# A hybrid SSM and neighbourhood-attention layer in four overlapped blocks, with attention's second product by halves of the array

## The chip, the cores and the metric

The kernel runs on the 8 cores of one Trainium2 chip. Core c computes the half s = c % 2 of the tokens of batch entry c // 2, with no exchange between cores. The metric is device time in microseconds of the slowest core. Kernel before: 2593.72 us, median of 3 runs (2592.48 to 2594.52).

## The reference

One layer over x of shape (4, 8192, 1024). Cut to what is computed:

```python
hn = rms_norm(h, norm_pre)
u_s, z_s, q, k, v, z_n = split(hn @ w_in)          # six times 512 columns
y_s = s5_bidirectional(u_s, ...)                   # 32 groups of 16 channels, 64 complex states
y_s = gelu(y_s)
y_s = y_s * sigmoid(y_s @ w_glu + b_glu) * silu(z_s)
y_n = neighborhood_attention_2d(q, k, v, na_rpb) * silu(z_n)   # 8 heads of 64, window 8 x 16
mix = concatenate([y_s, y_n]) @ w_out
h = h + rms_norm(mix, norm_post)
e = rms_norm(p @ w_ple, ple_norm)
out = h + sigmoid(h @ w_ple_gate) * e
```

A state runs over all 8192 tokens in each direction. So a core computes u for both halves, and the forward state over both, but outputs for its own 4096 tokens only. The grid of attention is 128 rows of 64 tokens.

## The kernel before, in words

`build` runs seven phases, each an `nc.Block` of its own, so that no engine enters a phase before all have left the last.

`phase_a` takes 64 tiles of 128 tokens in token order. ScalarE squares a tile and sums it (L223), GpSimd makes the reciprocal root (L209, L211, one column each), ScalarE scales (L225), TensorE transposes eight pieces (L248), VectorE evicts them times the gain (L289), and TensorE multiplies by `wu` (L262) for u and, in the own half, z. After 8 tiles `Tt` is transposed again into `U` (L274, L316).

`phase_params` computes powers of the discretised A and the matrices `BfS`, `CfS`, `T8` on VectorE, by a helper that waits for each instruction before the next (L397). `phase_r1` builds seven scaled copies of a pattern per group and direction (`JM`, L542), multiplies them with `BfS` (L590) and these with `U` (L606): the states' inputs `Zs`. `phase_scan` is the recurrence over 128 blocks of 64 tokens, five to six small VectorE instructions per step (L631, L647). `phase_r2` builds `MMb` (L737), `C64`, `Tz` and the outputs y. `phase_s` applies GELU, the GLU and z.

`phase_n` does the rest in one schedule written out by hand: iteration i goes from -10 to 34 and is cut into eight slots, one per head. A slot holds the scores of one head for the 128 queries of tile R (five products with 64 rows, L1250), ScalarE's exp (L1137, L1143), VectorE's product with the exponential of the bias table (L1372), and the second product of the head three slots back, five matmuls with 65 columns of values (L1265). The 65th column holds twos and gives the sum of the weights, so VectorE inverts 4 columns for four heads at once (L1385). Between the slots stand the projections of tile i + 6 or i + 7, the output product of tile i - 1 (L1314) and the gate of tile i - 2 (L1302).

The order of all that is the order in which the programs of the engines are written; `Banks` gives each product a PSUM bank and two semaphores, `full` and `free`:

```python
for i in range(-10, 35):
    slot(i, 0)
    slot(i, 1)
...
q.matmul(B.f32(k)[:, (hh % 4) * 65:(hh % 4) * 65 + 65], lhsT=PT[hh % 4][:, n, :],
         rhs=V[:, sg3 * 4 + pt, hh, :], start=(n == 0), stop=(n == len(info) - 1))
...
e.settle(q.reciprocal(out=rd, in_=pv[:, :, 64]))
```

## Time and profile before

| What | us |
|---|---|
| runs of the kernel before, median (lowest, highest) | 2593.72 (2592.48, 2594.52) |
| profiled execution, span of its slowest core, 3 | 2615.7 |
| its other cores | 2577.3 to 2610.6 |
| TensorE busy on core 3 | 1522.2 (58%) |
| VectorE busy | 1443.5 (55%) |
| ScalarE busy | 1009.8 (39%) |
| GpSimd busy | 186.8 (7%) |
| DMA | 128.29 MB, mean 49 GB/s |

The page has one time for the profiled execution, its span from the first to the last instruction of its slowest core; it lies 22 us over the median of the runs. Busy time of TensorE counts matmuls from issue to modelled end, which overlap. Shares are of the whole span. The phases differ, so the windows of each phase are the first thing to read.

### The profile page before, as it was taken

Reading aid. Unit: us, or ns where it says so; the run is one execution under the profiler, and the core shown is the slowest. Engines: PE = TensorE matmul, PEld = TensorE weight load, DVE = VectorE, ACT = ScalarE, POOL = GpSimd, SP = SyncE. Lnnn points to the kernel's source line nnn. Section 1 sums busy time; section 2 is a strip of 40 time slices with the busy share of each in tenths; the row PEclk is TensorE's granted clock in tenths of the full one; section 3 lists DMA queues with packets and bytes.
Section 4 is the critical chain, followed back from the end, with each engine's and each line's share of the span. In section 5 each row is a group of like instructions: output and inputs, shape, how many; then the busy total and the mean of one; then the engine's idle time right before and its main releaser. Section 6 shows DMA issues by size and latency. Waiting matters only on the chain. (4 is left out here: it accounts for less than half of the span.)

```text
span 2615.7 us, 35623 instructions; the slowest of 8 cores (2577.3 to 2615.7 us)
## 1 busy us (share of the span) xinstructions
PE 1522.2 (58%) x11040; PEld 868.0 (33%) x11040; DVE 1443.5 (55%) x2645; ACT 1009.8 (39%) x1939; POOL 186.8 (7%) x435
## 2 busy tenths in 40 slices
PE   3899900004810004655656328888888888898735
PEld 2444400003710003444522114444444444444422
DVE  3665469788976665555523214454545545554533
ACT  5654210102511333333332125465655546564534
POOL 2211000000000000000000220010101001000010
PEclk9777755556965557777755559778787887878767
DMA  6433010000000000000021392111112111111150
GB/s 169 148 119 129 33 38 0 17 0 1 3 1 1 0 10 8 1 1 1 1 57 42 88 169 87 47 59 58 71 51 76 57 57 60 57 50 41 53 79 24
DMA packets 59365, 128.29 MB, mean 49 GB/s; under 512 B 20400, under 2 KB 37296, under 8 KB 53808
## 3 DMA queue, kind: packets, MB, share of 16 engines
q1 hardware_dynamic: 29968, 93.75, 10.8%
q0 software_dynamic: 29216, 32.28, 6.3%
q8 instruction: 95, 1.56, 0.2%
q14 instruction: 86, 0.70, 0.1%
HBM read 115.30 MB, written 25.17 MB: 54 GB/s over the span
## 5 line engine op out<-in xcount | busy, mean ns | idle before, releaser
L753 PE MATMUL ps<-sb_CfS,sb_MMb 128*128 128x128 bf16 x448 | 47.4, 264 | 382.6 <-DVE sb_MMb L737 341.8
L1250 PE MATMUL ps<-sb_QT,sb_KT 64*128 64x128 bf16 x1264 | 166.6, 264 | 149.9 <-ACT sb_PT L1143 96.0
L262 PE MATMUL ps<-sb_wu,sb_hnT 128*128 128x512 bf16 x768 | 214.5, 441 | 0.0
L1372 DVE TENSOR_TENSOR sb_PT<-sb_PT,sb_tab 128x640 bf16<-128x640 bf16 (+1 forms) x256 | 121.9, 484 | 142.0 <-ACT sb_PT L1143 96.0
L1137 ACT ACTIVATE sb_PT<-ps 128x512 bf16<-128x512 f32 x256 | 151.9, 594 | 111.2 <-PE ps L1250 111.2
L1250 PEld LDWEIGHTS ps<-sb_QT,sb_KT 64*128 64x128 bf16 x1264 | 94.8, 112 | 231.6 <-issue 224.2
L753 PEld LDWEIGHTS ps<-sb_CfS,sb_MMb 128*128 128x128 bf16 x448 | 34.9, 117 | 389.4 <-issue 389.4
L1302 PE MATMUL ps<-sb_wgate,sb_h1T 128*128 128x512 bf16 x512 | 160.3, 483 | 1.2 <-DVE sb_h1T L1411 1.2
L389 PE MATMUL ps<-sb_CpS,sb_BnS 128*128 128x128 bf16 x64 | 7.1, 311 | 260.4 <-DVEq L490 260.4
L1355 PE MATMUL ps<-sb_hnTg,sb_wq 128*128 128x512 bf16 (+1 forms) x544 | 119.7, 380 | 21.0 <-DVE sb_V L1476 21.0
L1340 PE MATMUL ps<-sb_wq,sb_hnTg 128*128 128x512 bf16 x528 | 124.5, 390 | 0.0
L1314 PE MATMUL ps<-sb_wout,sb_mixT 128*128 128x512 bf16 x512 | 118.5, 386 | 0.0
L1441 DVE SCALAR_TENSOR_TENSOR sb_et<-sb_sg,sb_et 128x1024 f32<-128x1024 bf16 x32 | 39.2, 1225 | 142.6 <-ACT sb_sg L1177 142.6
L262 PEld LDWEIGHTS ps<-sb_wu,sb_hnT 128*128 128x128 bf16 x768 | 82.1, 110 | 102.8 <-issue 99.9
L289 DVE TENSOR_TENSOR sb_hnT<-ps,sb_npre 128x1024 bf16<-128x1024 bf16 x64 | 78.1, 1220 | 47.3 <-PE ps L248 47.2
L1265 PE MATMUL ps<-sb_V,sb_PT 128*128 128x65 bf16 x1264 | 103.0, 225 | 1.1 <-DVE sb_PT L1372 0.6
L225 ACT ACTIVATE sb_xs<-sb_xin,sb_rs 128x1024 bf16<-128x1024 f32 x64 | 73.5, 1148 | 73.9 <-POOL sb_rs L211 73.9
L697 DVE CAST sb_C<-ps 128x384 bf16<-128x384 f32 x64 | 35.7, 558 | 109.3 <-PE ps L753 109.3
L695 ACT ACTIVATE sb_C<-ps 128x512 bf16<-128x512 f32 x64 | 43.1, 673 | 136.7 <-PE ps L753 136.7
L389 PEld LDWEIGHTS ps<-sb_CpS,sb_BnS 128*128 128x128 bf16 x64 | 6.7, 146 | 260.9 <-issue 260.9
L1302 PEld LDWEIGHTS ps<-sb_wgate,sb_h1T 128*128 128x128 bf16 x512 | 60.3, 123 | 87.2 <-issue 60.0
L874 PE MATMUL ps<-sb_wglu,sb_ygT 128*128 128x512 bf16 x128 | 59.7, 620 | 49.6 <-DVE sb_ygT L914 47.3
(200 smaller groups left out, 3557.9 us busy)
## 6 DMA issues: line engine op xcount, KB each, us to landing
sb_xin<-x_all SPq DMA_DIRECT2D x32, 1024.0 KB, 5.6
sb_xinN<-x_all SPq DMA_DIRECT2D x34, 512.0 KB, 4.9
sb_xr<-x_all SPq DMA_DIRECT2D x32, 512.0 KB, 3.4
out<-sb_et POOLq DMA_DIRECT2D x32, 512.0 KB, 3.0
zs_d<-sb_zst SPq DMA_DIRECT2D x4, 1024.0 KB, 4.0
sb_zsl<-zs_d SPq DMA_DIRECT2D x4, 1024.0 KB, 5.6
mix_d<-sb_mixs SPq DMA_DIRECT2D x4, 1024.0 KB, 4.8
sb_wq<-w_in POOLq DMA_DIRECT2D x32, 128.0 KB, 16.2
```

Source lines behind the costliest of these rows:

```text
L225: q.activation(out=xs[s % 2][:], in_=xt, func=AF.Copy, scale=rs[:, s:s + 1]).then_inc(s_xs, 1)
L262: ins = q.matmul(B.f32(k), lhsT=hnT[hb][:, kt, j, :], rhs=wu[:, kt, c0:c0 + 512], start=(kt == 0), stop=(kt == 7))
L289: B.emptied(k, q.tensor_tensor(out=hnT[(s // 8) % 2][:, :, s % 8, :], in0=pT, in1=npre[:].unsqueeze(2).broadcast_to([128, 8, 128]), op=ALU ...
L753: ins = q.matmul(B.f32(k)[:, xx * 128:(xx + 1) * 128], lhsT=MMb[d][:, a + xx, :], rhs=CfS[:, d * 32 + t, :], start=True, stop=True)
L1137: ins = q.activation(out=PT[h % 4][:, 0:n4, :], in_=B.f32(k)[:, 0:n4 * 128].rearrange("p (a b) -> p a b", a=n4), func=AF.Exp)
L1250: ins = q.matmul(B.f32(k)[:, (n % 4) * 128:(n % 4 + 1) * 128], lhsT=KT[lo:lo + 64, hp, sg3 * 512 + pt * 128:sg3 * 512 + (pt + 1) * 128], r ...
L1265: ins = q.matmul(B.f32(k)[:, (hh % 4) * 65:(hh % 4) * 65 + 65], lhsT=PT[hh % 4][:, n, :], rhs=V[:, sg3 * 4 + pt, hh, :], start=(n == 0), s ...
L1302: ins = q.matmul(B.f32(k), lhsT=h1T[:, kt, :], rhs=wgate[:, kt, half * 512:(half + 1) * 512], start=(kt == 0), stop=(kt == 7))
L1314: ins = q.matmul(B.f32(k), lhsT=mixT[:, kt, :], rhs=wout[:, kt, half * 512:(half + 1) * 512], start=(kt == 0), stop=(kt == 7))
L1340: ins = q.matmul(B.f32(k), lhsT=hT[:, kt, cols], rhs=wq[:, kt, w0:w0 + 512], start=(kt == 0), stop=(kt == 7))
L1355: ins = q.matmul(B.f32(k)[:, 0:512 - x0], lhsT=wq[:, kt, w0 + ct * 128:w0 + (ct + 1) * 128], rhs=hT[:, kt, x0:512], start=(kt == 0), stop= ...
L1372: q.tensor_tensor(out=PT[h % 4][:, 0:n, :], in0=PT[h % 4][:, 0:n, :], in1=tab[:, h * 5:h * 5 + n, :], op=ALU.mult).then_inc(s["prob"], 1)
```

## The change

The whole program is replaced. Four blocks take the place of seven phases, tokens are laid out differently, and inputs come from the host as transposed tiles of 512 tokens (`xs`, `xn`, `xo`, `pT`), so no phase transposes x.

- `block_u`, 16 tiles alternating between the halves: x is loaded transposed and cast to bf16, u and z are products of weights (scaled by the gain) with x itself, and the scale per token is applied at the eviction. The mean of squares comes from a product with a matrix of 1/D. The parameters' powers and the B and C matrices are computed between evictions; u and the matrices go to DRAM.
- `block_m`, 17 rounds of two groups: B, C and T products, states by `tensor_tensor_scan` after a rotation (`twist`, `scan`, `untwist`), outputs y; and eight units of the k, v, q and z_n projections per round. GpSimd builds `MM`, normalises x in place and computes the angles.
- `block_a`, attention by strips: a query block is 8 rows of 64 tokens, an item is a pair of heads and a strip of 24 or 32 columns, with two blocks of 128 keys. 144 items, 36 groups of four.
- `block_t`, GLU, output, norm, gate, 32 tiles of 128 tokens.

In attention's second product the two heads of a pair go to the two column halves of the array, and their values fill one bank; the sums of weights come from 64 columns of twos, which fill another bank with the sum repeated over 64 partitions per head. The core of the diff, with what the prediction speaks of:

```diff
-            for n, (sg3, pt) in enumerate(info):
-                ins = q.matmul(B.f32(k)[:, (hh % 4) * 65:(hh % 4) * 65 + 65], lhsT=PT[hh % 4][:, n, :],
-                               rhs=V[:, sg3 * 4 + pt, hh, :], start=(n == 0), stop=(n == len(info) - 1))
...
+            def weighted(n):
+                i, hp, s, w, nb = item(n)
+                m = n // 4
...
+                if n % 4 == 0:
+                    e.wait_ge(s_mix, m - 1)
+                e.wait_ge(s_prob, n + 1)
+                nq = NC8[s] * w
+                ps = B.two[2 + m % 2]
+                for kb in range(nb):
+                    for bank in range(2):
+                        for h in range(2):
+                            rows = slice(64 * h, 64 * h + 64)
+                            v = Vb[(i + kb) % 3][:, s, hp, :]
+                            lhsT = v[:, 64:128] if bank else v[:, 128 * h:128 * h + 64]
+                            x0 = (h * nb + kb) * nq
+                            o0 = 512 * bank + C0[s] * w
+                            c7 = 2 * w if s == 3 and kb == 0 else nq
+                            ins = q.matmul(ps[rows, o0:o0 + c7], lhsT=lhsT, rhs=E[n % 4][:, x0:x0 + c7],
+                                           start=(n % 4 == 0 and kb == 0), stop=(n % 4 == 3 and kb == nb - 1 and c7 == nq))
...
+            def reciprocals(m):
+                n = 256 if m // 4 in (0, 8) else 512
+                ps = B.two[2 + m % 2]
+                e.wait_ge(s_pv, 4 * m + 4)
+                e.wait_ge(s_mix, m - 1)
+                q.reciprocal(out=rd[m % 2][:, 0:n], in_=ps[:, 512:512 + n]).then_inc(s_rec, 1)
...
+            for n in range(NI + 4):
+                if n < NI:
+                    prob(n)
+                if n >= 6 and n % 4 == 2:
+                    reciprocals((n - 6) // 4)
+                if n >= 7 and n % 4 == 3:
+                    gated((n - 7) // 4)
```

GpSimd multiplies the reciprocals by z_n between the two (`block_a`'s `pool_prog`), then `gated` multiplies the values by that. From `block_m`, the scan, the normalisation and a round of TensorE:

```diff
+            def scan(k):
...
+                        e.settle(q.tensor_tensor_scan(out=R[:, ri, dst], data0=P.rho[:, d, k:k + 1].broadcast_to([128, n]),
+                                                      data1=wr[:, ri, src], initial=0.0, op0=ALU.mult, op1=ALU.add))
...
+        def normed(e, q, i):
...
+                q.tensor_tensor(out=xs, in0=xs, in1=P.rsn[:, i + 1, :].unsqueeze(1).broadcast_to([128, 4, 512]),
+                                op=ALU.mult).then_inc(s_hn, 1)
...
+                if k < 16:
+                    states(k)
+                for dg in range(4):
+                    if k < 16:
+                        kk = ("T", k, dg)
+                        B.wait_read(e, ("C", k, dg))
+                        B.wait_empty(e, kk)
+                        q.matmul(B.f32(kk)[:, 0:128], lhsT=m[:, 0, dg, :], rhs=C[:, dg, 4, :], start=True, stop=True)
+                        B.filled(kk, q.matmul(B.f32(kk)[:, 128:512], lhsT=m[:, 0, dg, :],
+                                              rhs=C[:, dg, 0:3, :].rearrange("p a b -> p (a b)"), start=True, stop=True))
+                    if dg % 2:
+                        unit(8 * k + 4 + dg // 2)
```

And from `block_u`, VectorE's eviction, with the parameter work between the tiles, and GpSimd's last step:

```diff
+                B.emptied(k, q.tensor_tensor(out=dst[:, 2 * h:2 * h + 2, :],
+                                             in0=B.pair(k).rearrange("p (a b) -> p a b", a=2),
+                                             in1=rs_of(s).unsqueeze(1).broadcast_to([128, 2, 512]), op=ALU.mult))
...
+                if s in (1, 2):
+                    powers(s - 1)
+                if s == 4:
+                    coefs(0)
+                if s == 9:
+                    coefs(1)
+                if s in d_chunk:
+                    bchunk(d_chunk[s])
...
+            for i in range(8):
+                q.tensor_copy(out=P.rsn[:, 1 + i, :].rearrange("p (c r j) -> p c r j", c=8, r=8),
+                              in_=rs[:].rearrange("p j (c r) -> p c r j", c=8)[:, :, 8 * i:8 * i + 8, :])
```

How the instructions of VectorE stand in attention, before: slots of `phase_n` in the middle of the program (`sb_PT` the weights of a head, `sb_rden` the reciprocals, `sb_h`, `sb_et` the tail's tiles).

```order
L1411 COPY sb_h1T<-ps 128x1024
L1372 TENSOR_TENSOR sb_PT<-sb_PT,sb_tab 128x640
L1385 RECIPROCAL sb_rden<-ps 128x4
L1386 TENSOR_TENSOR sb_wt<-sb_zn,sb_rden 128x256
L1391 TENSOR_TENSOR sb_mixt<-ps,sb_wt 128x256
L1394 ISA
L1372 TENSOR_TENSOR sb_PT<-sb_PT,sb_tab 128x640
L1422 TENSOR_TENSOR sb_hnTg<-ps,sb_npre 128x8x128
L1372 TENSOR_TENSOR sb_PT<-sb_PT,sb_tab 128x640
L1433 COPY sb_pT<-ps 128x256
L1372 TENSOR_TENSOR sb_PT<-sb_PT,sb_tab 128x640
L1441 SCALAR_TENSOR_TENSOR sb_et<-sb_sg,sb_et 128x1024
```

Now, in `block_a` (`sb_E` the weights of two heads, `sb_x` the table, `sb_rd` the reciprocals):

```order
L1352 TENSOR_TENSOR sb_E<-sb_E,sb_x 128x768
L1366 TENSOR_TENSOR sb_mixn<-ps,sb_rd 128x64x8
L1352 TENSOR_TENSOR sb_E<-sb_E,sb_x 128x768
L1352 TENSOR_TENSOR sb_E<-sb_E,sb_x 128x1024 x2
L1359 RECIPROCAL sb_rd<-ps 128x512
L1352 TENSOR_TENSOR sb_E<-sb_E,sb_x 128x768
L1366 TENSOR_TENSOR sb_mixn<-ps,sb_rd 128x64x8
```

The reciprocal went from 4 columns to 512, and it and the gating stand alone among the products with the table; the output's work is in another block.

TensorE in a round of `block_m` (`sb_x` x, `sb_wn` a weight, `sb_Ub` u, `sb_Bs`, `sb_Cs`, `sb_Ts` the round's matrices, `sb_ST` the states):

```order
L950 MATMUL ps<-sb_Ub,sb_Bs 64x256 x4
L953 MATMUL ps<-sb_Ub,sb_Bs 64x128 x4
L1015 MATMUL ps<-sb_Cs,sb_mt 128x128
L1016 MATMUL ps<-sb_Cs,sb_mt 128x384
L1015 MATMUL ps<-sb_Cs,sb_mt 128x128
L1016 MATMUL ps<-sb_Cs,sb_mt 128x384
L934 MATMUL ps<-sb_x,sb_wn 128x512 x8
L1015 MATMUL ps<-sb_Cs,sb_mt 128x128
```

Projections of 8 matmuls with 512 columns now stand between the small products of the SSM, which before had phases of their own.

GpSimd in the same block (`sb_MM` the scaled patterns, `sb_rsn` the scale per token, `sb_ya`, `sb_yb` angles):

```order
L799 TENSOR_TENSOR sb_MM<-sb_cst,sb_sc 128x512 x4
L811 TENSOR_TENSOR sb_x<-sb_x,sb_rsn 128x2048 x2
L821 TENSOR_SCALAR sb_ya<-sb_cst,sb_fr 128x256
L821 TENSOR_SCALAR sb_ya<-sb_cst,sb_fr 128x128
L822 CAST sb_yn<-sb_ya 128x384
L823 CAST sb_yb<-sb_yn 128x384
L824 TENSOR_TENSOR sb_ya<-sb_ya,sb_yb 128x384
```

Such wide instructions are new on GpSimd, which before had single columns and DMA issues.

## Rows read from the trace of the kernel before

**Rows 1.** Windows, core 3, one per phase: stretch, length, busy time by engine, PEclk, DMA, GB/s.

```profile
0.00:336.00 336.00, 269.00 (x1536) 138.20 (x1536) 178.32 (x192) 161.09 (x225) 52.46 (x142) 0.83 0.38 120
336.00:627.00 291.00, 7.18 (x65) 6.74 (x66) 234.63 (x348) 14.85 (x12) 0.00 (x0) 0.51 0.03 9
627.00:732.00 105.00, 94.00 (x1536) 79.15 (x1536) 101.38 (x127) 60.59 (x193) 0.00 (x0) 0.97 0.01 2
732.00:982.00 250.00, 0.00 (x0) 0.00 (x0) 165.36 (x706) 50.80 (x129) 0.00 (x0) 0.51 0.02 4
982.00:1306.00 324.00, 188.57 (x1888) 147.71 (x1888) 177.91 (x208) 107.03 (x145) 0.00 (x0) 0.75 0.01 2
1306.00:1486.00 180.00, 105.30 (x416) 38.57 (x416) 52.76 (x98) 50.31 (x57) 1.34 (x2) 0.55 0.16 50
1486.00:2616.00 1130.00, 858.19 (x5600) 457.67 (x5600) 533.17 (x969) 565.15 (x1178) 132.99 (x291) 0.77 0.25 66
```

**Rows 2.** List of waits, core 3: who waited for whom, total us, times, longest.

```profile
PE ps L753 <- DVE sb_MMb L737: 341.8, 34, 253.7
```

**Rows 3.** Timeline, TensorE of cores 7, 3 and 0: start, length, instructions.

```profile
273.88 27.79 PE L262 MATMUL ps<-sb_wu,sb_hnT 128*128 128x512 bf16 x128
...
294.69 35.09 PE L262 MATMUL ps<-sb_wu,sb_hnT 128*128 128x512 bf16 x128
...
273.43 27.57 PE L262 MATMUL ps<-sb_wu,sb_hnT 128*128 128x512 bf16 x125
```

**Rows 4.** Windows inside those two stretches, core 7, then core 3.

```profile
274.00:301.00 27.00, 27.00 (x127) 12.21 (x125) 11.89 (x17) 4.18 (x7) 0.00 (x0) 1.00 0.02 8
...
296.00:329.00 33.00, 33.00 (x123) 13.56 (x122) 10.64 (x16) 4.18 (x7) 0.00 (x0) 0.79 0.00 1
```

**Rows 5.** Timeline, TensorE of core 3 in the first SSM pass.

```profile
641.23 0.56 PE L590 MATMUL ps<-sb_JM,sb_BfS 128*128 128x128 bf16 x7
641.63 0.22 PE L590 MATMUL ps<-sb_identJ,sb_BfS 128*128 128x128 bf16 x1
641.85 0.67 PE L606 MATMUL ps<-sb_U,sb_B 128*64 128x64 bf16 x16
```

**Rows 6.** Lines by form, VectorE, core 3: count, busy us, mean ns, idle before.

```profile
L397 DVE TENSOR_TENSOR sb_m<-sb_Wre,sb_P 128x1024 f32<-128x1024 f32 x16 | 19.6, 1225 | 1.7
L300 DVE CAST sb_Tt<-ps 128x512 bf16<-128x512 f32 x64 | 44.3, 692 | 36.9 <-PE ps L262 35.7
L1372 DVE TENSOR_TENSOR sb_PT<-sb_PT,sb_tab 128x640 bf16<-128x640 bf16 x240 | 115.3, 488 | 104.1 <-ACT sb_PT L1143 96.0 <-DVE sb_mixt L1391 7.9
L1372 DVE TENSOR_TENSOR sb_PT<-sb_PT,sb_tab 128x512 bf16<-128x512 bf16 x16 | 6.6, 422 | 38.0 <-ACT sb_PT L1137 37.5 <-DVE sb_mixt L1391 0.4
L1385 DVE RECIPROCAL sb_rden<-ps 128x4 f32<-128x4 f32 x64 | 11.2, 175 | 0.0
L449 DVE RECIPROCAL sb_s_den<-sb_s_den 128x32 f32<-128x32 f32 x2 | 0.7, 353 | 0.2
L1450 DVE TENSOR_TENSOR sb_s<-sb_s 128x1 f32<-128x1 f32 x32 | 5.1, 159 | 29.3 <-ACT sb_h1b L1194 29.3
```

**Rows 7.** Lines by form, ScalarE, core 3.

```profile
L1137 ACT ACTIVATE sb_PT<-ps 128x512 bf16<-128x512 f32 x256 | 151.9, 594 | 111.2 <-PE ps L1250 111.2
L1143 ACT ACTIVATE sb_PT<-ps 128x128 bf16<-128x128 f32 x240 | 66.6, 277 | 0.1
L695 ACT ACT_TABLE_LOAD x1 | 1.3, 1283 | 9.3 <-PE ps L753 9.3
```

**Rows 8.** Lines by form, GpSimd, core 3.

```profile
L209 POOL TENSOR_SCALAR sb_rs<-sb_ss 128x1 f32<-128x1 f32 x64 | 12.2, 191 | 220.2 <-ACT sb_xs L223 220.2
L1071 POOL TENSOR_TENSOR sb_s<-sb_s,sb_nhalfN 128x1 f32<-128x1 f32 x64 | 35.4, 553 | 10.1 <-POOL sb_s L1070 0.9
```

**Rows 9.** Spans and mean granted clock by die.

```profile
die 1 (median of its cores): 2588.8 us, clock 0.730
```

**Rows 10.** DMA view, core 3, 1520 to 1560 us, weights loading with a cast.

```profile
DMA packets 8109, 6.65 MB, mean 166 GB/s; under 512 B 5509, under 2 KB 6012, under 8 KB 8108
```

More of the change, by code:

```diff
@@ L201, in pool_prog @@
+            for dd in d_ust + d_zst + d_bst + d_cs:
+                dd.wait_all(e)
         def pool_prog(q):
             e = c.pool.on(q)
[L203 to L211 removed]
```

2703 lines of the change are left out of this document (1389 added, 1314 removed).

## The prediction

> **What bounds the kernel now.** I read the stages first, since every phase ends in a barrier. The windows [rows 1] give the time of each: projection 336 us, parameters 291, first SSM pass 105, state recurrence 250, second pass 324, gating 180, attention with the tail 1130. No engine bounds the sum. In 541 us (parameters and recurrence) TensorE does 7 us of work, and the list of waits says why [rows 2]: TensorE waited 253.7 us at a stretch for the first `MMb` after the recurrence. The reader is to see that the program is a chain of stages, each held by another engine, and that a change which overlaps them gets TensorE's idle time.
>
> Next the price of TensorE's work. "Busy" means little, as matmuls overlap; the timeline gives the rate. Core 7 does 128 matmuls of 512 columns in 27.79 us [rows 3], 0.217 us each, at a granted clock of 1.00 [rows 4]. Core 3 needs 35.09 us for the same 128 [rows 3], 0.274 us each, at 0.79 [rows 4]. Small ones come from the first SSM pass: 7 of 128 columns in 0.56 us, less 0.22 for a lone one, over 6: 0.057 us; 16 of 64 columns in 0.67 us [rows 5].
>
> Last, prices of the other engines [rows 6 to 8]. VectorE: 1.225 us for 1024 f32 elements, 0.69 for 512, 0.488 and 0.422 us for 640 and 512 in bf16 with both inputs in SBUF, so 0.155 + 0.52 ns per element: 0.56 for 768, 0.69 for 1024, 1.22 for 2048. ScalarE from PSUM: 0.594 for 512 and 0.277 for 128, so 0.17 + 0.83 ns per element: 1.02 for 1024, 0.81 for 768. The reciprocal: 0.175 us for 4 columns, 0.353 for 32, so 6.4 ns per column, and 3.4 us for 512.
>
> **The change.** Nothing of the old order is left, so I price the new blocks whole, at full clock, and take all 2615.7 us of the old span away. Durations are absolute; they come from core 3's profiled execution, whose span is 22 us over the median of the runs (2593.7), while die 1 (2588.8) is near it [rows 9]. My sum is for an undisturbed run, to be set against the median.
>
> *Block U* (statistics, u, z, parameters). TensorE: 784 matmuls of 512: 170 us. VectorE: square sums 16 x (1.22 + 0.69 + 0.42) = 37; 48 evictions of 1024 at 1.225 = 59; weights 24 x 0.35 = 8; powers and coefficients of 672 wide tables 41 (672 f32 elements cost 0.155 + 1.04 ns each, 0.86); eight B chunks at 3 x 1.225 + 0.6 = 34; some 100 handovers 7: 186 us. SyncE's queue stores u by 8 DMAs a tile behind the tile's evictions, and its matrices behind those; only a staging buffer two tiles later waits for them. Loads: 23 bf16 tiles of 1.05 MB; casting loads moved 166 GB/s here [rows 10], so 146 us, with stores beside them, below the two engines and close. TensorE and VectorE hold each other: three bank pairs cover two evictions, and a powers block of 10 us stops TensorE. I add 18. The start is 20 us (2.1 MB of x and u weights take 13 at that rate, and VectorE scales the weights), the tail 10: GpSimd's 8 reshuffles of 512 come after TensorE's last matmul. **235 us.**
>
> *Block M* (SSM and projections, 17 rounds). Projections: 1088 x 0.217 = 236. SSM per round: B 4 x 0.217, C 16 x 0.057, T 4 x (0.057 + 0.16), states 16 x 0.109 + 16 x 0.057, outputs 2.64: 7.9 us, times 16 = 126. TensorE: 362 us, 21.8 per round. ScalarE 16 per round (8 evictions at 0.6, 4 at 0.49, table 1.5, two table loads at 1.28 [rows 7], units and y 5) and VectorE 15 lie beside it. So does the recurrence: it is a scan of 256 and 128 along the free axis, 4 per round, where the old one was 128 steps in series, 250 us [rows 1]. A scan shows in no row; as a two-input operation it costs 0.42, at most twice that, and neither counts. What is queued behind a wait: the T banks are freed only by VectorE's lag-0 masks, behind the twist (2.5 us); TensorE's third T waits about 1 us, and ScalarE's angle table stands ahead of its T evictions: 2 us per round, 32. Entering, TensorE waits for GpSimd's first matrices and normed tile, 20. **415 us.**
>
> GpSimd is the unknown: it gets 2048 (matrices) + 2048 (normed, mean) + 3072 (angles) elements per round, and no row shows it wide. From one-element rows it is 1.2 times VectorE (191 against 159 ns) or, with the power, 3.5 times (553) [rows 6, 8]; on 1.2 ns per element that is 1.4 to 4.2. I take 2, near the plain row: 16 us per round, hidden. At 4.2 it is 32 us, and the block 150 us longer. The Trainium skill (GPSIMD Engine Reference, section 3.1) gives 4497 ns against VectorE's 2293 for an add of 2048 f32; by it the round is 18 us and the sum stays.
>
> *Block A* (attention, 36 groups of 4 items). Per full group VectorE: products with the table 2 x 0.56 + 2 x 0.69 = 2.5; the reciprocal of 512 sums 3.4, since each of 128 partitions now repeats them where the old kernel inverted 4 columns (rows of order in the section on the change); gating 0.8; then 1.3 us in which it waits for GpSimd's product of reciprocal and gate. 8.0 us, 28 times, and about half, 4.2, for the 8 edge groups: 258. ScalarE: 4 exps, 3.7 us per group, 133 in all with the tables: hidden. TensorE: 16 score matmuls of 224 columns on average and 32 halves of 224: 10,752 columns, 4.5 us at 2.4 GHz and 9 at 1.2 if each has the array alone, half that if two heads share it. The halves therefore don't set the time, unless they run alone at the low clock (1 us per group, in my range). Start with table exps 14. **272 us.**
>
> *Block T* (output, gate, GLU, 33 steps). TensorE: 1280 x 0.217 + 256 x 0.057 = 292. VectorE: 1.225 + 2 x 0.69 + 0.69 + 1.3 + 1.225 + 1.3 + 0.69 = 7.8 per step, with 11 handovers 8.9: 285. ScalarE 6.4 per step. Two engines near full, with GpSimd's square roots between them and its wide add beside: 33 on top; four opening steps and the last drain 20. **345 us.**
>
> 235 + 415 + 272 + 345 = 1267, four starts and ends of blocks at a guess of 8 us each: **1300 us**, half the old time.
>
> **Rivals.**
>
> *The lower clock.* Core 3 ran its projection at 0.79 of full clock [rows 4], core 7 at full, under the same program. The new kernel keeps TensorE streaming in U, M and T on all cores. At 0.274 us per matmul: U +14 (VectorE covers most), M 1088 x 0.057 + 126 x 0.22 = +90, T 1280 x 0.057 = +73, less 30 of stalls that vanish under it: **1445**. Against it, core 7 held full clock through 128 back-to-back matmuls, and so did core 0 of core 3's own die [rows 3]. The Trainium skill (TensorE: Matmul & The Clock Gate, Part 1) says that three cores of a die on dense matmuls bring that die to 13/16; core 3 shows such a level while core 0, on the same die, doesn't, so the trace agrees in the level and not in its reach. Chance 0.3.
>
> *GpSimd binds M* at the upper end of its price, or blocks VectorE where both want SBUF: **1440**, chance 0.13.
>
> *Cheap reciprocal.* If 512 columns cost like a copy (0.69), A falls to ScalarE's 133 + 14 and the time to **1175**. Against it stand both reciprocal rows. Chance 0.07.
>
> *Slower than before.* GpSimd has about 177,000 elements per partition on chains TensorE waits for (29,000 in U, 115,000 in M, 33,000 in T), where the old kernel gave it single columns. With A at 272 and 70 of starts, the total reaches 2594 when an element costs (2594 - 342) / 177,000 = 12.7 ns. Ten times VectorE's price; no row is near. **2594 and more**, chance 0.01. The change does what it says, by the order of instructions; that two halves share the array is the one claim no row shows, and A doesn't hang on it.
>
> **How the numbers follow.** Forecast 0.49, lower clock 0.3, GpSimd 0.13, reciprocal 0.07, slower 0.01. The likeliest case is 1300. Stalls that I priced at 83 us in all (18, 32, 33) could be 40 or 150: 1255 to 1370. The range reaches up past the two middle rivals and down to the cheap reciprocal: 1190 to 1470. A measurement of this kernel tells 0.2% from no change (5 us); all cases but one are far faster: 0.98 faster, 0.01 the same, 0.01 slower.
>
> **What would show it.** In the new profile: U about 235, M 415, A 272, T 345 us, from TensorE's stretches; a 512 column reciprocal of 3.4 us; 512 column matmuls at 0.217 us each and a granted clock near 1.0 in M and T (0.81 there: the first rival); GpSimd's 1024 element products at 2.2 us (over 4: the second); VectorE over 85% busy in A with TensorE waiting for it. I am wrong if A is held by ScalarE, if M's round is over 26 us at full clock, or if T's step is over 11.

## The result, and the profile after

The changed kernel takes **1627.74 us** (median), the kernel before beside it 2594.12 us: a ratio of 0.6274, 95% interval 0.6264 to 0.6284. It is faster, and 328 us over the forecast of 1300, outside the range of 1190 to 1470. Times are medians of all runs of a kernel; where some of them ran longer with one die at a lower granted clock (one of four of the changed kernel, 1663.75 us), the ratio and its interval are of the others, and for `u_mm`, with two such runs of five, so is the time. The page is of core 2, span 1626.2 us; the other cores have 1611.9 to 1624.8.

I read the stages first, as before [rows 1]. The windows of core 2, one per block (stretch, length, busy time by engine, PEclk, DMA, GB/s), U, M, A, T:

```profile
0.00:311.00 311.00, 192.53 (x769) 80.87 (x784) 218.53 (x254) 87.91 (x75) 93.75 (x78) 0.86 0.80 147
311.00:857.00 546.00, 409.65 (x2479) 220.56 (x2528) 314.73 (x513) 199.86 (x405) 278.28 (x248) 0.88 0.36 95
857.00:1170.00 313.00, 170.22 (x1776) 85.67 (x1776) 206.02 (x215) 133.25 (x150) 43.57 (x41) 0.57 0.41 108
1170.00:1627.00 457.00, 345.00 (x1505) 148.54 (x1536) 241.78 (x258) 188.04 (x289) 135.50 (x164) 0.86 0.31 93
```

I forecast 235, 415, 272 and 345, and 32 for the seams that these windows contain. The misses are 76, 131, 41 and 112: every block is longer, and in none is an engine full. The list of waits, TensorE's, says for whom it stood:

```profile
PE ps L1594 <- DVE sb_h1T L1624: 74.2, 32, 2.9
PE ps L401 <- DVE sb_ssum L459: 72.6, 9, 14.8
PE ps L1323 <- DVE sb_E L1352: 72.2, 65, 2.5
PE ps L1299 <- DMA sb_Kb<-k_d: 52.2, 2, 38.0
PE ps L1015 <- DVE sb_tm L1113: 43.8, 32, 9.4
PE ps L934 <- DVE sb_zg L1052: 24.0, 6, 4.3
PE ps L412 <- DVE sb_wu L562: 22.8, 3, 18.0
PE ps L934 <- DVE sb_Vs L1041: 22.0, 12, 3.3
PE ps L993 <- POOL sb_MM L799: 18.7, 2, 18.2
```

One wait stood for 254 us before [rows 2]; now there are many, most of them short and for VectorE; the 38 us for K stand at the start of A. But VectorE was busy only 60% of the span. The lines by form show why it was late: some of its operations have twice or three times their length, others of the same kind do not.

```profile
L1359 DVE RECIPROCAL sb_rd<-ps 128x512 f32<-128x512 f32 x28 | 93.9, 3353 | 0.0
L441 DVE TENSOR_TENSOR sb_m<-sb_Wim,sb_P 128x1024 f32<-128x1024 f32 x8 | 17.1, 2143 | 0.8
L1091 DVE TENSOR_TENSOR sb_tt<-sb_R,sb_rt 128x256 f32<-128x256 f32 x64 | 55.9, 873 | 5.9
L1120 DVE TENSOR_TENSOR sb_Ts<-sb_tm 128x128 bf16<-128x128 f32 x32 | 34.0, 1063 | 3.3
L1067 DVE TENSOR_TENSOR sb_tt<-ps,sb_rt 128x384 f32<-128x384 f32 x64 | 35.7, 558 | 156.9 <-PE ps L953 151.5 <-DVE sb_tt L1067 0.5
L1113 DVE TENSOR_TENSOR sb_tm<-ps,sb_cst 128x128 f32<-128x128 f32 x64 | 18.4, 288 | 20.5 <-ACT sb_Ts L902 8.4 <-DVE sb_tt L1067 5.6 <-DVE sb_tm L1117 4.2
```

The reader is to see three things. The reciprocal is what I said, 3.353 us. L1120, an addition, and L1113, a product, have 128 x 128 elements; L1113, with an input in PSUM, takes 288 ns, and L1120, with both in SBUF, 1063. And a product of 1024 f32 elements, 1225 ns before [rows 6], takes 2143. GpSimd, idle before but for columns, now works beside them:

```profile
L811 POOL TENSOR_TENSOR sb_x<-sb_x,sb_rsn 128x2048 bf16<-128x2048 bf16 x18 | 73.9, 4124 | 0.0
L1482 POOL TENSOR_TENSOR sb_et<-sb_et,sb_h 128x1024 f32<-128x1024 f32 x32 | 75.2, 2349 | 241.9 <-DVE sb_et L1604 241.9
```

Both are near the 2 ns per element that I took.

### The profile page after: what moved, and what is told of

It reads as the page before. It is cut to its first block and busy times, and to the rows that moved or that the text cites. A ratio compares the mean times of both kernels' runs of the same rounds, so it can differ in the third digit from the quotient of the medians.

```text
span 1626.2 us, 21559 instructions; the slowest of 8 cores (1611.9 to 1626.2 us)
## 1 busy us (share of the span) xinstructions
PE 1117.4 (69%) x6529; PEld 535.7 (33%) x6624; DVE 981.1 (60%) x1239; ACT 609.1 (37%) x919; POOL 551.1 (34%) x531
## 5 line engine op out<-in xcount | busy, mean ns | idle before, releaser
L1276 ACT ACTIVATE sb_E<-ps 128x1024 bf16<-128x1024 f32 (+5 forms) x144 | 116.8, 814 | 160.9 <-PE ps L1299 160.1
L1323 PE MATMUL ps<-sb_E,sb_Vb 128*64 128x256 bf16 (+4 forms) x1088 | 116.9, 353 | 85.4 <-DVE sb_E L1352 72.2
L1482 POOL TENSOR_TENSOR sb_et<-sb_et,sb_h 128x1024 f32<-128x1024 f32 x32 | 75.2, 2349 | 241.9 <-DVE sb_et L1604 241.9
L1259 POOL TENSOR_TENSOR sb_rd<-sb_rd,sb_Zb 128x512 f32<-128x512 f32 (+1 forms) x36 | 41.0, 1140 | 254.4 <-DVE sb_rd L1359 254.4
L430 PE MATMUL ps<-sb_x,sb_wu 128*128 128x512 bf16 x465 | 117.3, 410 | 1.4 <-DVE sb_ust L474 0.6
L1352 DVE TENSOR_TENSOR sb_E<-sb_E,sb_x 128x1024 bf16<-128x1024 bf16 (+3 forms) x128 | 69.5, 578 | 70.8 <-ACT sb_E L1276 70.4
L1359 DVE RECIPROCAL sb_rd<-ps 128x512 f32<-128x512 f32 (+1 forms) x36 | 107.9, 2997 | 0.0
L934 PE MATMUL ps<-sb_x,sb_wk 128*128 128x512 bf16 x279 | 83.3, 450 | 34.9 <-DVE sb_zg L1052 24.0
L1299 PE MATMUL ps<-sb_Qb,sb_Kb 64*128 64x256 bf16 (+3 forms) x544 | 67.6, 339 | 57.1 <-DMA sb_Kb<-k_d 52.2
L934 PE MATMUL ps<-sb_x,sb_wq 128*128 128x512 bf16 x249 | 64.4, 407 | 22.4 <-DVE sb_Vs L1041 22.0
L1604 DVE SCALAR_TENSOR_TENSOR sb_et<-sb_sg,sb_et 128x1024 f32<-128x1024 bf16 x32 | 39.2, 1225 | 61.2 <-ACT sb_sg L1536 61.2
L932 PE MATMUL ps<-sb_wv,sb_x 128*128 128x512 bf16 x271 | 73.8, 417 | 0.9
L811 POOL TENSOR_TENSOR sb_x<-sb_x,sb_rsn 128x2048 bf16<-128x2048 bf16 x18 | 73.9, 4124 | 0.0
```

Of the source, the lines that this page charges most:

```text
L430: ins = q.matmul(B.pair(k)[:, (ct % 2) * 512:(ct % 2) * 512 + 512], lhsT=w[:, kt, ct * 128:(ct + 1) * 128], rhs=x[:, kt, :], start=(kt == ...
L811: q.tensor_tensor(out=xs, in0=xs, in1=P.rsn[:, i + 1, :].unsqueeze(1).broadcast_to([128, 4, 512]), op=ALU.mult).then_inc(s_hn, 1)
L932: ins = q.matmul(B.f32(k), lhsT=x[:, kt, cs], rhs=wv[:, kt, :], start=(kt == 0), stop=(kt == 7))
L934: ins = q.matmul(B.f32(k), lhsT=W[nm][:, kt, cs], rhs=x[:, kt, :], start=(kt == 0), stop=(kt == 7))
L1276: B.emptied(k, q.activation(out=E[n % 4][:, 0:2 * m].rearrange("p (h m) -> p h m", h=2), in_=B.pair(k).rearrange("p (h m) -> p h m", h=2)[ ...
L1299: ins = q.matmul(B.pair(k)[:, 512 * h + kb * nq:512 * h + kb * nq + nq], lhsT=Kb[(i + kb) % 3][rows, hp, 128 * s:128 * s + 128], rhs=rhs, ...
```

## The experiments

Each kernel is an edit of the changed kernel; differences are to its 1627.7 us. Each batch had its own runs of the kernel before beside it, with a median of 2593 to 2597 us in all but one. In that one (`m_dve2`, `u_mm`, `t_warm`, `a_half`) they lay between 2590.5 and 2628.6, so its ratios are known to about 1%.

### Block T: order, wait and clock

A step takes 13.57 us where I had 8.9. TensorE's timeline of one step of the changed kernel, and VectorE's (start, length, idle before in brackets):

```profile
1401.33 1.03 PE L1584 MATMUL ps<-sb_x,sb_wglu 128*128 128x512 bf16 x4
1405.00 5.30 PE L1594 MATMUL ps<-sb_wgate,sb_h1T 128*128 128x512 bf16 x15 [2.65 <-DVE sb_h1T L1624]
1410.14 1.03 PE L1554 MATMUL ps<-sb_wout,sb_mixn 128*128 128x512 bf16 x4
...
1402.59 0.69 DVE L1615 SCALAR_TENSOR_TENSOR sb_x<-sb_tzs,sb_x 128x512 bf16<-128x512 bf16 x1 [3.35 <-ACT sb_tzs L1516]
1403.45 0.69 DVE L1618 SCALAR_TENSOR_TENSOR sb_x<-sb_x 128x512 bf16<-128x512 bf16 x1 [0.17 <-DVE sb_x L1615]
1404.06 0.68 DVE L1624 COPY sb_h1T<-ps 128x1024 bf16<-128x1024 bf16 x1
```

Two losses stand here. TensorE is idle for 2.65 us, because the copy that it needs is queued on VectorE behind two products that wait for ScalarE. And its next 16 matmuls take 5.14 us until the following product starts, not 16 x 0.217 = 3.47: of the first ten intervals between them seven are 0.43 us long, the rate of 1.2 GHz.

**t_first.** VectorE's copy goes ahead of the two products:

```diff
+                if 1 <= t < 33:
+                    k = ("trn", t - 1)
...
+                    B.emptied(k, q.tensor_copy(out=h1T[(t - 1) % 2][:].rearrange("p a b -> p (a b)"), in_=B.b16(k)))
                 n = t + 4
                 if n < 32:
...
-                if 1 <= t < 33:
-                    k = ("trn", t - 1)
...
```

> Block T, VectorE's order only: the copy of the transposes (h1T) goes ahead of the two products on z. In the changed kernel VectorE waits 3.35 us a step for ScalarE's tanh with that copy queued behind it, TensorE then waits 2.65 us a step before the gate product, and the first ten of its 16 matmuls come 0.43 us apart, not 0.217. Theory (a wait in the wrong place): both losses go, 2.65 + 1.9 = 4.5 us of the step of 13.57; the next limit is VectorE with its waits at about 10, so 3.5 to 4.5 us a step, 110 to 145 us in all, 1485 to 1520 us, and no pair of matmuls at 0.43 us in the middle of T. Rival (the long loop square sum, GpSimd's root, h1, cast, transpose sets the step): the step stays near 13 us and the time within 15 us of 1628. The same copy also decides between two readings of the slow matmuls: if they follow the idle stretch, they go with it; if they belong to the gate product's own operands, they stay.

1585.86 us, 42 less, between the numbers of the theory and of the rival. Both losses at the gate went, and the step fell to 9.1, 10.6 and 10.7 us, but in every fourth step they came back in another place. TensorE's timeline of this run:

```profile
1311.95 1.02 PE L1554 MATMUL ps<-sb_wout,sb_mixn 128*128 128x512 bf16 x4 [1.39 <-DVEq L1637]
...
1336.86 1.87 PE L1554 MATMUL ps<-sb_wout,sb_mixn 128*128 128x512 bf16 x4 [5.01 <-DVE sb_x L1654]
1338.52 1.91 PE L1554 MATMUL ps<-sb_wout,sb_x 128*128 128x512 bf16 x4
```

The output product of a new group of four needs VectorE's last mix, which closes its step. Behind 1.39 us of idle time the matmuls kept 0.217 us; behind 5.01 us they ran at 0.43, though they are another product with other operands. So the slow matmuls came with the idle stretch and not with the operands of the gate product.

**t_warm** keeps the wait and takes the idle time out of it:

```diff
+                    B.wait_empty(e, k)
+                    for i in range(12):
+                        q.matmul(B.pair(k)[:, 0:512], lhsT=ident[:], rhs=X.wgate[:, i % 8, 0:512], start=True, stop=True)
                     B.wait_read(e, ("trn", t - 1))
-                    B.wait_empty(e, k)
```

> Block T: while TensorE waits for the copy of the transposes it does 12 matmuls of 512 columns into the bank pair that the gate product is to overwrite, 2.6 us of work that changes nothing of the result. The wait stays where it was. Theory (TensorE's clock falls to its lower level behind the idle 2.65 us): the gate's 16 matmuls then come 0.217 us apart from the first on, the granted clock in T is 1.00 instead of 0.87, and the step falls from 13.57 to about 11.7: 27 x 1.9 = 50 us, 1570 to 1590 us. Rival (the slow matmuls belong to the gate product, e.g. its operands just written): they stay 0.43 us apart and the time is 1628 or a little more.

1595.09 us, 33 less, short of the 38 to 58 expected, by adding 384 matmuls. The window of this run, core 0:

```profile
1240.00:1480.00 240.00, 231.82 (x1164) 107.49 (x1187) 147.51 (x159) 115.87 (x180) 83.60 (x100) 1.00 0.35 107
```

The same stretch of the changed kernel, core 2:

```profile
1240.00:1480.00 240.00, 189.82 (x831) 82.45 (x846) 134.24 (x144) 104.23 (x162) 73.85 (x90) 0.89 0.34 98
```

Three steps of four fell to about 11.8 us, as expected; the fourth stayed at 13.2, where the wait for the mix came next. That the clock took a share of T is shown.

**t3** adds to `t_first` two moves: the mix ahead of the product h1, and GpSimd's wide add behind its roots. The second of them:

```diff
-                    e.wait_ge(s["et"], u + 1)
-                    q.tensor_tensor(out=et[u % 4][:], in0=et[u % 4][:], in1=h1[u % 3][:], op=ALU.add).then_inc(s["fin"], 1)
...
                         q.tensor_tensor(out=dst, in0=dst, in1=nhalf[:], op=ALU.pow).then_inc(s[rsn], 1)
+                if t >= 2:
+                    u = t - 2
+                    e.wait_ge(s["et"], u + 1)
+                    q.tensor_tensor(out=et[u % 4][:], in0=et[u % 4][:], in1=h1[u % 3][:], op=ALU.add).then_inc(s["fin"], 1)
```

> Block T, order only, three moves: the copy of the transposes first (as in the run t_first), VectorE's mix ahead of the product h1, GpSimd's wide add behind its roots. In t_first three of four steps took 9.1, 10.6 and 10.7 us and the fourth 16.8, with TensorE waiting 5.0 us for the mix of the step before and then running 12 to 16 matmuls at 0.43 us. Theory (each long wait of TensorE costs itself and the slow matmuls behind it): the fourth step falls to the others, and those to 9 to 10 us, near my priced 8.9: 32 x 9.5 = 304 against 32 x 11.7 in t_first, so 55 to 75 us below it, 1510 to 1530 us. Rival (ScalarE's or VectorE's chain of about 11 us sets the step in any order): 1560 to 1580 us.

1542.31 us, 85 less than the changed kernel and 44 less than `t_first`, short of the 55 to 75. All steps are alike now, but 10.43 us long, not 9.5. The timelines of VectorE and GpSimd in this run show where a microsecond of it can lie:

```profile
1390.38 1.28 DVE L1642 SCALAR_TENSOR_TENSOR sb_h<-ps,sb_rr,sb_npost 128x1024 f32<-128x1024 f32 x1
1391.86 2.41 DVE L1647 TENSOR_TENSOR sb_h<-sb_h,sb_xo 128x1024 f32<-128x1024 f32 x1 [0.20 <-DVE sb_h L1642]
...
1390.84 2.34 POOL L1489 TENSOR_TENSOR sb_et<-sb_et,sb_h 128x1024 f32<-128x1024 f32 x1
```

GpSimd's add ran until 1393.18, and VectorE's, 1.23 us long where nothing is beside it, ended 1.1 us after that. The move put the two side by side; no run separates them again.

### Blocks U and M: what GpSimd costs VectorE

**u_cout** leaves GpSimd's products for the C matrices out (all three for six chunks, two for the others), so these are not computed.

```diff
-            e.settle(q.tensor_tensor(out=m1p[:], in0=wre, in1=pa, op=ALU.mult))
-            e.settle(q.tensor_tensor(out=m2p[:], in0=wim, in1=pb, op=ALU.mult))
...
+            if ch < 2:
+                q.tensor_tensor(out=Cst[cb][:].rearrange("p g (k h) -> p g k h", h=16), in0=wre, in1=pa,
+                                op=ALU.mult).then_inc(s_c, 1)
+            else:
+                q.tensor_scalar(out=Cst[cb][:, :, 0:1], in0=Cst[cb][:, :, 0:1], scalar1=sgn, scalar2=None,
+                                op0=ALU.mult).then_inc(s_c, 1)
```

> Block U: GpSimd's three products of 1024 elements for the C matrices are left out for six of eight chunks, and cut to one for the other two, so the C matrices are not computed; VectorE's, ScalarE's and TensorE's instructions stay. In the changed kernel VectorE's product of 1024 f32 elements takes 1.23 us alone and 2.8 to 3.1 beside GpSimd's, and about 5.3 us a chunk are lost so. Theory (the two engines shut each other out of SBUF): VectorE's products all fall to 1.23 us, and U gets 25 to 45 us shorter: 1583 to 1603 us. Rival (VectorE simply has too much to do in the chunk tiles, and GpSimd lies beside it): under 8 us.

1603.99 us, 24 less: 1 us outside the theory's range of 25 to 45, well above the rival's. VectorE's lines in block U of this run; the same two had 2143 and 620 ns in the changed kernel:

```profile
L443 DVE TENSOR_TENSOR sb_m<-sb_Wim,sb_P 128x1024 f32<-128x1024 f32 x8 | 11.4, 1431 | 0.8
L461 DVE TENSOR_TENSOR sb_ssum<-sb_sq 128x512 bf16<-128x512 bf16 x16 | 6.8, 425 | 3.0 <-DVE sb_sq L443 2.8
```

TensorE's wait for the sums fell from 72.6 to 42.8 us. The rest I put down to VectorE's own work in tiles that have a chunk. VectorE's busy time in U fell by 37 us: 218.5 before, 181.2 in the first 287 us of this run. Not only two-input operations got shorter: a product of one SBUF input with a column (`sb_Bst`, 1024 bf16 elements) went from 1431 to 486 ns.

**u_mm** takes two of VectorE's three sums away and gives TensorE three more matmuls a tile (four quarters with the ones, not their sum).

```diff
-                B.filled(k, q.matmul(B.f32(k), lhsT=ones[:], rhs=ssum[s % 2][:], start=True, stop=True))
+                for i in range(4):
+                    ins = q.matmul(B.f32(k), lhsT=ones[:], rhs=sq[s % 2][:, i, :], start=(i == 0), stop=(i == 3))
```

> Block U: the second and third sum of squares (1.1 and 0.62 us on VectorE, 1024 and 512 elements) go; TensorE sums four quarters with four matmuls of the ones instead of one. TensorE waits 72.6 us for these sums now. Theory (VectorE is full in the tiles with chunks, and TensorE waits for it in order): VectorE loses 1.7 us a tile, TensorE gains 0.65 of work, the net lies on the chain in about the half of the tiles that wait: 10 to 25 us less, 1603 to 1618 us. Rival (the loop square, sum, mean, root through ScalarE sets the tile): within 6 us of 1628, or slower by TensorE's 10 us.

1605.38 us, 22 less (1611.73 and 16 less as the median of all five), with TensorE's wait at 42.7 us. The ratio's interval is 0.6108 to 0.6248, clear of 0.6274 and wide, so there is a gain and its size is open.

**m_lag** moves two masks of VectorE ahead of the twist:

```diff
-                    twist(k)
                     lag0(k, 0)
                     lag0(k, 1)
+                    twist(k)
```

> Block M, VectorE's order only: the first two lag-0 masks go ahead of the twist. TensorE waits 43.8 us in 32 waits before the third and fourth T products for those masks. Theory (bank freed late by order): that wait falls under 10 us, the round from 30.7 to about 29 us, 25 to 35 us in all: 1593 to 1603 us. Rival (VectorE's whole round, lengthened by GpSimd, sets the round): the wait only moves to the evictions of v and of the gate, and the time stays within 8 us of 1628.

1633.04 us, 5 more: the rival. The wait of L1015 fell from 43.8 to 15.2 us, and the waits for v and the gate (L934) rose from 46.0 to 86.7. This order was not the cause in M.

**m_poolout** leaves GpSimd's matrices, norm products and angles out from the third round on (one element each), so the rounds compute with stale tables.

```diff
+                if k >= 2:
+                    q.tensor_copy(out=MM[k % 2][:, dg, 4, 0:1], in_=MM[k % 2][:, dg, 4, 0:1]).then_inc(s_mm, 1)
+                    continue
...
```

> Block M: from the third round on GpSimd's scaled matrices, its norm products and its angles are left out (one element each instead), so those rounds compute with stale tables; the other engines' instructions stay. Theory (GpSimd's 16 us a round shut VectorE out, and VectorE's late evictions then stop TensorE, which also drops its clock): VectorE's untwist products fall from 0.87 us on average to 0.42, the round from 30.7 to 24 to 26 us, near my 23.8 with stalls: 65 to 95 us, 1533 to 1563 us. Rival (order and bank waits, with nothing of GpSimd in them): the round stays over 29 us, the gain under 25 us.

1537.36 us in two runs, 90 less. The round, from start to start of the states' products, fell from 30.7 to 24.3 us (21.8 of TensorE and 2 of stalls were priced); 14 rounds by 6.4 us are the 90. VectorE's lines of M in this run, beside 873, 1063, 558 and 288 ns above:

```profile
L1100 DVE TENSOR_TENSOR sb_tt<-sb_R,sb_rt 128x256 f32<-128x256 f32 x60 | 25.8, 431 | 5.6
L1129 DVE TENSOR_TENSOR sb_Ts<-sb_tm 128x128 bf16<-128x128 f32 x30 | 8.8, 292 | 3.1
L1076 DVE TENSOR_TENSOR sb_tt<-ps,sb_rt 128x384 f32<-128x384 f32 x56 | 31.3, 558 | 114.5 <-PE ps L962 109.8 <-DVE sb_tt L1076 0.5
L1122 DVE TENSOR_TENSOR sb_tm<-ps,sb_cst 128x128 f32<-128x128 f32 x58 | 16.7, 288 | 11.3 <-DVE sb_tt L1076 5.3 <-DVE sb_tm L1126 3.7 <-DVE sb_zg L1061 2.3
```

Of these, only the products with two inputs in SBUF had been longer. The Trainium skill (SBUF — State Buffer, Who interferes with whom) says that VectorE and GpSimd share one pair of ports by an exclusive lock, and that a VectorE instruction with two SBUF inputs contends with a GpSimd one that reads SBUF, while one with at most one SBUF input, outside its two-port modes, does not. The trace agrees: 1063 against 292 ns for the one kind, 558 against 558 for the other.

**m_dve** moves the norm products and angles to VectorE, in full.

```diff
-            normed(e, q, -1)
-            angles(e, q, 0)
...
                 unit(8 * k + 1)
+                if k + 1 < 16:
+                    angles(e, q, k + 1)
...
                 unit(8 * k + 6)
+                if k % 2 == 0 and k <= 14:
+                    normed(e, q, k // 2)
```

> Block M: GpSimd's norm products and angles (12 of its 16 us a round) go to VectorE, which has 7 us of idle time before the twist of each round; nothing is left out. Adding up alone, VectorE gets some 3 us of angles and 2.3 us of products more a round. Theory (the two engines shut each other out of SBUF, so work on GpSimd costs VectorE its own duration): VectorE's other operations fall back to the durations of m_poolout (L1117's from 1.1 to 0.35, L1091's from 0.93 to 0.43 us), its busy time a round hardly rises, and the round falls from 30.7 to 24.5 to 27 us; the entry gets 10 us shorter, as GpSimd's chain of products and angles is in front of it: 60 to 110 us, 1518 to 1568 us. Rival (the loss in M is load on VectorE, whichever engine makes it): the round stays at 30 or rises, 1610 to 1700 us.

1620.29 us, 7 less: the rival's time, but not its reason. VectorE's other operations did fall (L1091's product to 424 ns), and rounds with no norm product took 26 us. The others took 35, as TensorE waited 71.1 us in 8 waits for the two products, which stood last before the round that needs them, at 4.44 us each on average: some 6.6 for the first, beside GpSimd's matrices, and 2.3 for the second.

**m_dve2** puts one norm product a round ahead of the twist, where VectorE waits for TensorE, a round earlier:

```diff
                 unit(8 * k + 3)
+                if k <= 14:
+                    normed(e, q, (k + 1) // 2, (1 - k % 2,))
```

> Block M again with products and angles on VectorE. In m_dve VectorE's other operations did fall back to their own durations, but both norm products of a tile (4.45 us each with GpSimd's matrices beside) stood right ahead of the round that needs them, and TensorE waited 71.1 us in 8 waits for them. Now one product a round, ahead of the twist, where VectorE waits for TensorE, and a round earlier. Theory (place, not load): these waits go and the round is 25 to 27 us: 1628 - 16 x (30.7 - 26) = 1553, range 1535 to 1570 us. Rival (VectorE's load, now some 20 us of 24, or its lock with the matrices, holds the round at 29 or more): 1595 us or more.

1568.91 us, 59 less, with rounds of 24.7 to 31.2 us. VectorE is busy 209.5 us of the 280 from 400 to 680, 174.1 in the changed kernel, and the block is faster all the same. The untwist's product takes 856 ns again, so GpSimd's matrices still hold VectorE up. VectorE's line of the norm product in this run:

```profile
L806 DVE TENSOR_TENSOR sb_x<-sb_x,sb_rsn 128x2048 bf16<-128x2048 bf16 x10 | 22.8, 2284 | 0.0
```

At 2.28 us it no longer lies beside GpSimd's work. Place, not load, was what `m_dve` had lost. The ratio's interval is wide (0.5935 to 0.6125), and still clear of 0.6274.

### Block A: the reciprocal, the start and the halves

**a_nodiv** makes a copy of the reciprocal, so the division is left out.

```diff
-                q.reciprocal(out=rd[m % 2][:, 0:n], in_=ps[:, 512:512 + n]).then_inc(s_rec, 1)
+                q.tensor_copy(out=rd[m % 2][:, 0:n], in_=ps[:, 512:512 + n]).then_inc(s_rec, 1)
```

> Block A: the reciprocal of 512 sums becomes a copy of them, so the division is left out. 3.35 us becomes about 0.69. My forecast (VectorE with its wait for GpSimd is the chain of A) has the group fall from 7.54 to some 5 us, where TensorE at the low clock (4 score groups of 0.45, 4 weighted of 1.0) and ScalarE's 3.7 us come next: 28 x 2.5 + 4 = 65 to 75 us, 1553 to 1563 us. Rival (the exps and scores set the group): under 20 us.

1560.23 us, 67 less, as expected: VectorE's reciprocal was on the path.

**a_ln** computes it on ScalarE:

```diff
+                e.settle(q.activation(out=r, in_=ps[:, 512:512 + w], func=AF.Ln))
+                q.activation(out=r, in_=r, func=AF.Exp, scale=-1.0).then_inc(s_rec, 1)
```

> Block A: the reciprocal goes from VectorE (3.35 us) to ScalarE as exp(-ln(x)) in two operations of 512, 0.6 us each, in the order in which VectorE had it. In block U the changed kernel alternates the two functions with no table load between them. Theory (VectorE's reciprocal is what holds A, and ScalarE has room: 3.7 of 7.54 us): nearly the gain of the run without division, 67 us, less what 1.2 us on ScalarE costs when ScalarE is near the limit: 45 to 70 us, 1558 to 1583 us. Rival (each group needs table loads, 2 x 1.28 us, or the long chain exp, table, weighted sums, reciprocal, gate now binds): under 25 us.

1555.80 us, 72 less, at least as much as leaving the division out (the two intervals overlap). The group falls from 7.54 to 5.10 us. ScalarE's timeline shows a full engine, but for 0.46 us a group:

```profile
1003.18 1.02 ACT L1285 ACTIVATE sb_E<-ps 128x1024 bf16<-128x1024 f32 x1 [0.46 <-PE ps L1311]
1004.10 0.59 ACT L1269 ACTIVATE sb_rd<-ps 128x512 f32<-128x512 f32 x1
1004.79 0.63 ACT L1270 ACTIVATE sb_rd<-sb_rd 128x512 f32<-128x512 f32 x1
1005.32 2.50 ACT L1285 ACTIVATE sb_E<-ps 128x768 bf16<-128x768 f32 x3
```

**a_late** asks for T's weights while A is under way.

```diff
+                late = {4: ("wglu", X.wglu), 8: ("wout", X.wout), 12: ("wple", X.wple), 14: ("pT", X.pT), 20: ("wgate", X.wgate)}
+                if m in late:
+                    nm, t = late[m]
+                    X.d[nm].start(q.dma_start(out=t[:], in_=dr[nm]))
```

> Start of block A: 8 MB of weights for block T are asked for when A is under way, not at its start. In the changed kernel TensorE's first scores come 41 us after M's last matmul: 16 us until the last stores have landed, 21 us for K, Q and the table, with the DMA engines over 90% busy, and then 13 us more for V. Theory (the weights' transfers share the engines with K and V): the 21 fall to 10 or so and the 13 to under 5: 12 to 25 us, 1603 to 1616 us. Rival (the start is latency, or the weights then come late for T): within 6 us of 1628.

1606.84 us, 21 less, with its runs between 1595 and 1613. The wait for K fell from 52.2 us in two waits to 32.9 in one, that for V from 13.0 to 1.1.

**a_alone, a_alone2, a_half** ask whether the halves of the array run side by side. The first two change the order of an item's matmuls:

```diff
-                for kb in range(nb):
-                    for bank in range(2):
-                        for h in range(2):
+                for h in range(2):
+                    for kb in range(nb):
+                        for bank in range(2):
```

(`a_alone2`; `a_alone` swaps only the two inner loops.) 

> Block A, order of the matmuls only: for each half of the array first its values, then its ones, so that neighbours want the same half. In the changed kernel eight weighted matmuls of 256 columns take 1.00 us at a granted clock near 0.6, 0.125 each, where one alone at 1.2 GHz would need 0.213. Theory (two halves run side by side when neighbours want different halves): the eight take some 1.7 us, TensorE's busy time in A rises by about 0.7 x 4 x 30 = 80 us; as VectorE holds the group at 7.54 with TensorE at 5.8 of it, the time rises by 0 to 60 us. Rival (the rate comes from elsewhere, such as a higher clock within the group): the eight stay at 1.0 us and the time at 1628.

> Block A, order of the matmuls only: all of an item's matmuls of the lower half of the array, then all of the upper. The run a_alone changed neighbours only in pairs and left eight matmuls of 256 columns at 1.00 us, where 2048 columns in a row would need 1.71 at 1.2 GHz, or 0.85 at 2.4. Theory (two halves side by side, in order, each matmul waits for its own half only): four in a row on one half can't share, the eight take 7 of 8 single times, 1.4 to 1.6 us. Rival (they never shared, and the rate is another thing, for instance a clock above the mean of 0.6 while the burst lasts): 1.0 us as before. In time, 0 to 50 us more by the first, 0 by the second.

1631.15 and 1631.41 us in one run each, and eight matmuls of 256 columns took 1.00 us in both: the rival's number, twice. That would be the end of the claim, had the theory not assumed that a matmul waits for the one ahead of it on the other half. **a_half** leaves the upper head's out in the full groups:

```diff
-                        for h in range(2):
+                        for h in range(2 if n < 16 or n >= 128 else 1):
```

> Block A, full groups: the upper head's weighted sums and sums are left out, so each item has four of its eight matmuls, all on the lower half of the array. Both changes of order left the eight at 1.00 us. Theory (the halves do share the array, and the order among neighbours doesn't matter to it): four on one half take what four take alone at 1.2 GHz, 0.80 to 0.87 us, nearly as long as the eight. Rival (no sharing, a matmul of 64 output columns is simply cheaper): four take 0.50 us.

TensorE's timelines: eight matmuls in `a_alone2`; in this run four, and the scores behind them:

```profile
1012.81 1.07 PE L1323 MATMUL ps<-sb_E,sb_Vb 128*64 128x256 bf16 x8
...
1014.97 1.06 PE L1323 MATMUL ps<-sb_E,sb_Vb 128*64 128x256 bf16 x4
1015.97 0.50 PE L1299 MATMUL ps<-sb_Qb,sb_Kb 64*128 64x192 bf16 x4
```

Four on one half take 1.00 us as well, at the same granted clock of 0.50, and the kernel 1624.36 in one run. So the second head's four had cost nothing: the halves share the array, whatever the order within an item.

### Together

**c1** is `t3`, `a_ln`, `a_late` and `m_dve` in one kernel, **c3** has `m_dve2` in the place of `m_dve`, and `u_mm`. 

> All of it together: T's three moves (-85 us by itself), A's division on ScalarE (-72), A's late weights (12 to 25), M's products and angles on VectorE (60 to 110). They lie in four blocks with barriers between them, so by my reading they add: 1628 - 85 - 72 - 18 - 85 = 1368, range 1335 to 1400 us. If the granted clock is a budget that a denser program overdraws, the sum falls short by over 30 us, and 512-column matmuls come 0.27 us apart or more where nothing stops them.

1444.75 us. The forecast had the gain of `m_dve` wrong; with its measured 7 the single gains give 1442, so in this kernel they add.

> All that helped, together: T's three moves (-85), A's division on ScalarE (-72) and late weights (-21), M's products and angles on VectorE in their second place (-59), U's sums on TensorE (-16). Their sum by single runs gives 1628 - 253 = 1375 us; c1, with the first place of M's work, came within 2 us of its own sum (1442 to 1445). Theory (four blocks with barriers between them: gains add): 1365 to 1390 us. Rival (TensorE's clock or the transfers of a denser program give part back): over 1400 us.

**1390.45 us**, ratio 0.5358 (0.5339 to 0.5376), faster than both kernels and 15% under the changed one. It lies 22 us over the sum of the single gains (16 over the 1375 expected, which has 16 for `u_mm`); as `u_mm` and `m_dve2` are known to 1% only, I can't say that any of it is interaction.

## Why the prediction was wrong

**Right.** The direction, and the reason: TensorE's idle stretches of the old kernel are gone. The prices of single operations held: 0.217 us per matmul of 512 where nothing stands before it; the reciprocal 3.353 against 3.4; exp 1.025 and 0.812 against 1.02 and 0.81; GpSimd's 1024 elements 2.35 against 2.2; the scan 0.78 under my bound of 0.84. Block A's mechanism was right: VectorE, with its wait for GpSimd, holds the group, at 7.54 against 8.0, busy 120.0 of the 140 us from 1000 to 1140 (86%; I said over 85). That the halves share the array, which A didn't hang on, is true (`a_half`).

**"16 us per round, hidden"** is the step that failed, in M (131 us) and in part in U. GpSimd's duration was right, and it did lie beside TensorE, but not beside VectorE: VectorE's two-input operations waited for it. I had this as half of a rival, "or blocks VectorE where both want SBUF", with a chance of 0.13 together with a GpSimd twice as slow. It needed no slow GpSimd: `m_poolout` brings the round to 24.3 us, near the 23.8 priced. M's entry was a second, smaller miss: 20 us priced, 54 measured (18.7, 9.4, 8.7 and 17.6 in five waits for GpSimd and ScalarE).

**"33 on top" in T** is the second. I added up the engines' busy time (8.9 us a step), not the queue: the copy of the transposes stands on VectorE behind a wait for ScalarE. That is 2.65 us, and the clock takes 1.7 more behind it: 13.57 - 2.65 - 1.7 = 9.2, near my 8.9. The terms were near, their order was not looked at; and no run reached that sum, as other waits came next (10.43 in `t3`). T's opening, 47 us until the first gate product against 20 for opening and drain together, is the rest.

**"I add 18" in U** has both errors in small: TensorE waited 72.6 us for sums queued on VectorE behind chunks. VectorE was busy 218.5 us where I had 186, and 181.2 without GpSimd's products (`u_cout`), so my price left out what GpSimd costs it. Leaving these products out takes 30 us of the wait; the rest I put down to VectorE's load in those tiles, with which `u_mm` is in line without settling it.

**Start and seams.** I had 14 us for A's start and 8 per seam. Scores begin 38 us after M's last product (855.1 to 893.1): stores must land, and 8 MB of weights for T stand beside K and V. `a_late` takes 21 us of it away.

**The lower clock**, my first rival at 0.3, did not come as I meant it, as a steady 0.79 to 0.81 [rows 4]: all eight cores of `t_warm` held 1.00 for 240 us of dense matmuls. The Trainium skill (TensorE: Matmul & The Clock Gate, Part 1) has a die go to 13/16 when three of its cores are dense; these 240 us of `t_warm` don't show it. Yet the granted clock of the changed kernel was 0.88 in M and 0.86 in T, where I had said near 1.0. What came was the lower level, 0.50 (1.2 GHz), mostly behind idle stretches: in T 24 steps by 1.7 us, 41, in M some 34 and in U some 21, by which the recorded matmuls of 512 exceed 0.217 us each. I had priced idle time as idle time only.

So each of the stated signs for "wrong" but A's came up: M's round over 26 us, T's step over 11. The range failed because its stalls, 83 us with 150 as the far end, were guesses on top of busy sums; TensorE's listed waits came to 104 us in U, 146 in M and 104 in T.

## What to carry to other kernels

Sum up each engine's queue in its order, not its busy time: ask of every operation that another engine needs what stands ahead of it and what that waits for. Work moved to GpSimd is not free while VectorE reads two operands from SBUF; here moving 12 us a round back to VectorE, at the right place, made the kernel 59 us faster. And an idle stretch of TensorE can cost more than its length, as the lower clock level can follow it.
